# A hybrid decoder step on one NeuronCore: another order of work in the sample group's attention

## Chip, cores and metric

The kernel runs on one core of a Trainium2 chip. The metric is the device time of one execution in microseconds (us), as the median over runs. The five engines are PE (TensorE), DVE (VectorE), ACT (ScalarE), POOL (GpSimd) and SP (SyncE, which here only issues transfers). Each runs its own instruction list in order, and semaphores tie the lists together.

## What is computed

Two layers of a decoder for a prompt of 512 tokens and eight sampled sequences of 4 tokens (32 sample tokens, so T = 544 columns). Each layer projects a normalised input, runs three mixers (GLA, mLSTM, differential attention), gates and merges their outputs, and then runs a SwiGLU feed-forward block and an embedding step. The part that matters here is the sample group's attention over a paged cache, and the merge:

```
past_k = cache_k[l][page_table]; past_v = cache_v[l][page_table]   # 8 sequences x 2 pages of 128 keys
s = where(k_pos <= q_pos, q . [past_k, k] / sqrt(d), -inf)          # 4 heads x 2 queries each
a = softmax(s);  w = a[first] - lam * a[second]
o_d = rmsnorm(w @ [past_v, v]) * (1 - lam_init)

gates = sigmoid(xn @ w_gate)                                        # 1024 -> 3 x 1024
merged = gates0 * (o_a @ w_a) + gates1 * (o_m @ w_m) + gates2 * (o_d @ w_d)
```

## The kernel before

**Weights as chunks and pieces.** Every fp32 product is made of three fp32r products (high x high, low x high, high x low). Weights arrive as chunks of 512 KB in four buffers `raw`, are split into `wH` and `wL` (two buffers each), and are then used by PE. For the merges POOL does the whole split (`both_loop`, L559; L570 and L576), for chunk n only when PE is through with chunk n-2. A chunk's load may start when the low half of chunk n-4 is split (`load_chunk`, L541). A merge of one branch has 12 chunks: four times (gate, gate, branch). `merge_piece` (L1959) cuts a chunk into four pieces of 12 matmuls (L630); 3 x 48 pieces make the three merges of a layer. A piece that begins an output waits for the chunk's `wL` and for the output two before it to be taken out of `G`, which has two places.

**Fills.** PE's list in `attention_pe` (L1776) is written by hand. Its small attention steps wait for other engines, and between them stand `fill(n)`: the next n merge pieces. When the sample attention begins, 62 pieces (0 to 61) have been used. In all, 104 pieces stand ahead of `embed_pe` (L2020), and 40 behind it. Pieces 48 to 95 belong to the second merge, pieces 96 on to the third, which from piece 104 on needs the finished attention output.

**Sample attention.** Two groups g of four sequences. For each group PE turns eight key pages (L1871) with one piece after each, and makes scores (L1876, L1880) after every second page. Then one piece, a wait for the weights `d_es`, three transposes (L1888), one piece, a wait for DVE's reduced weights (`st_red`), and the value products (L1904): 4 matmuls for each of eight value pages, each page behind a wait for its transfer, with a piece after the wait for every second page. Then one piece (behind a wait that the last value product is out, `v_used`), and a transpose of the result (L1912) that waits for DVE's copy `d_o`. ACT copies turned keys (`d_KT`, L1675) and takes the exponentials (L1678); DVE takes the maximum (L1747), scales the weights (L1749 to L1751) and reduces them (L1758, L1761).

**Outputs on DVE and ACT.** `merge_output` (L1925) takes the 16 outputs of each merge out of `G`, in order: a gate's output by L1937, ACT's tanh on it (`gate_sigmoid`, L1920), a branch's output by L1952, which ends by setting `out_taken` (L1954), and its sum by L1955. DVE's list says how many outputs it takes at which place (`outputs(n)`); ACT's says where it does two gates (`gates(2)`).

**SP's queue** (`layer_sp`, L829) mixes, in one order: key pages (`key_pages`, into 4 buffers `d_kr`, page n after page n-4 is turned), value pages (`value_pages`, into 4 buffers `d_V`, page n after page n-4 is used), and weight chunks. After the pages come a wait for the finished attention (`sp_copied`), the loads of `p_tok`, and the other chunks of the third merge.

Of the kernel before, what the change touches and what calls it, by code (L numbers as in the profile page):

```python
# [31 lines left out]
ALU = mybir.AluOpType  # L32
# [10 lines left out]
PT = SEQ // P  # L43
# [61 lines left out]
class Numbers:  # L105
# [22 lines left out]
    "vpage3": 64, "v_used": 16, "qbd_ready": 9, "ss_ps": 8, "ss_nm": 2, "ss_e": 2, "ss_w": 2, "st_ps": 2, "st_red":  # L128
# [11 lines left out]
def program(nc, a, c, o):  # L140
    ctx = ExitStack()
    with ctx:
# [296 lines left out]
        s.qbd_ready, s.ss_ps, s.ss_nm, s.ss_e, s.ss_w = signals("qbd_ready ss_ps ss_nm ss_e ss_w")  # L439
# [382 lines left out]
        def engines_of(layer):  # L822
# [6 lines left out]
            def layer_sp(sp):  # L829
# [129 lines left out]
                key_pages(12)  # L959
                load_next()  # L960
                value_pages(8)
                load_next()
                value_pages(12)
# [3 lines left out]
                for chunk in chunks2[:2]:  # L967
                    merge_load(2, chunk)
                sp.wait_ge(s.sp_copied, past(s.sp_copied) + 2)
# [632 lines left out]
            def attention_act(act, step, gates):  # L1602
# [62 lines left out]
                for g in range(2):  # L1665
                    for j in range(4 * PAGES):
                        n = 4 * PAGES * g + j
                        if n in (3, 5):
                            branch2_high(act, (n - 3) // 2, slice(0, SEQ))
                        act.wait_ge(s.tok_ps, past(s.tok_ps) + TOK["page"] + n + 1)  # L1670
                        if j % PAGES == 0 and n:
                            act.wait_ge(s.ss_ps, past(s.ss_ps) + n // PAGES)
                        if n == 4 * PAGES + 7:
                            gates(2)
                        act.activation(d_KT[:, :, (j % PAGES) * PAGE:(j % PAGES + 1) * PAGE],  # L1675
                                       M[:, 2 + n % 2, :].rearrange("p (h k) -> p h k", h=HEADS), ACT.Copy).then_inc(s.tok_copied, 1)
                    act.wait_ge(s.ss_nm, past(s.ss_nm) + g + 1)
                    act.activation(d_es[:, :], M[:, 0, 0:2 * PAGE + NS], ACT.Exp, bias=d_nm[:, 0:1],  # L1678
                                   accum_out=d_l[:, 0:1]).then_inc(s.ss_e, 1)
                    gates(2)  # L1680
# [9 lines left out]
            def attention_dve(dve, step, outputs):  # L1690
# [41 lines left out]
                for g in range(2):  # L1732
                    if g == 0:
                        outputs(2)
                        for q in range(2):
                            branch2_scaled(dve, q, slice(0, SEQ))
                        outputs(2)
                    else:
                        outputs(4)
                    dve.wait_ge(s.ss_ps, past(s.ss_ps) + 4 * (g + 1))  # L1740
                    if g == 0:
                        dve.wait_ge(s.e_ready, past(s.e_ready) + 2 * PT * HEADS)
                        dve.wait_ge(s.w_ready, past(s.w_ready) + PT * HEADS)
                        dve.wait_ge(s.kstore, past(s.kstore) + 16 * 5)
                        step(dve.memset(d_wTz[:, :], 0.0))
                        step(dve.memset(d_wTn[:, :, :], 0.0))
# [3 lines left out]
                    step(dve.tensor_tensor(d_rc[:, 0:1], d_rc[:, 0:1], lam[:, 6:7], ALU.mult))  # L1750
                    dve.tensor_scalar(d_es[:, :], d_es[:, :], d_rc[:, 0:1], None, ALU.mult).then_inc(s.ss_w, 1)  # L1751
# [10 lines left out]
                    branch2_low(dve, step, g, slice(0, SEQ))  # L1762
                    outputs(2)
# [12 lines left out]
            def attention_pe(pe, fill):  # L1776
# [84 lines left out]
                for g in range(2):  # L1861
# [34 lines left out]
                    for j in range(4):  # L1896
                        for pg in range(PAGES):
                            n = PAGES * (4 * g + j) + pg
                            pe.wait_ge(s.vpage[n % 4], past(s.vpage[n % 4]) + 16 * (n // 4 + 1))
                            if pg:  # L1900
                                fill(1)
# [11 lines left out]
                fill(2 * 48 - fill.n)  # L1913
# [3 lines left out]
                fill(4)  # L1917
# [339 lines left out]
            def layer_pe(pe):  # L2257
# [18 lines left out]
                fill(4)  # L2276
# [245 lines left out]
```

## Time and profile before

| | us |
|---|---|
| median of 3 runs (2323.2 to 2330.46) | 2327.76 |
| the profiled execution, its own time | 2324.61 |
| span of the profiled execution | 2322.8 |

| engine | busy, us (share of the span) | instructions |
|---|---|---|
| PE | 2247.9 (97%) | 17964 |
| DVE | 995.6 (43%) | 1254 |
| ACT | 666.3 (29%) | 1004 |
| POOL | 1135.9 (49%) | 765 |

The span runs from the first to the last instruction; about 2 us of the execution's own time lie around it. In the rows below, "x12" is the number of instructions of a group, and the bracket at the end of a timeline row is the engine's idle time before it and what ended that. A column of PE's granted clock tells 1.00 for the full 2.4 GHz.

### The profile page before, as it was taken

How to read it: one execution, taken by the hardware profiler on the slowest of the kernel's cores; microseconds unless marked ns; L12 is line 12 of the kernel's file. 1: busy time of each engine (PE TensorE's matmuls, PEld its weight loads, DVE VectorE, ACT ScalarE, POOL GpSimd, SP SyncE). 2: the span in 40 equal slices, each digit the busy share in tenths (PEclk: the TensorE clock that was granted, in tenths of full speed). 3: DMA queues.
4: the chain of work that ended last, by engine and by line, in shares of the span. 5: the costliest groups of instructions: out<-in, count | busy, mean ns of one | idle time of the engine just before them, and what ended most of it. 6: DMA issues, size and time to landing. Idle time of an engine off the chain costs nothing.

```text
span 2322.8 us, 43264 instructions
## 1 busy us (share of the span) xinstructions
PE 2247.9 (97%) x17964; PEld 2158.1 (93%) x17964; DVE 995.6 (43%) x1254; ACT 666.3 (29%) x1004; POOL 1135.9 (49%) x765
## 2 busy tenths in 40 slices
PE   7999999998999999999999999999999999999998
PEld 7989898987999999999998989888889999999997
DVE  3262744642454434312625357265234534442234
ACT  3222214342133222222423031233311422222234
POOL 4464545554744434444546545455456434434444
PEclk9999999999999999999999999999999999999999
DMA  5522316235242332233344241331443332222231
GB/s 140 143 56 71 79 46 131 74 91 148 83 130 84 89 90 82 75 88 100 83 118 101 55 103 46 66 124 43 142 123 114 98 91 84 87 86 76 86 97 57
DMA packets 371675, 213.76 MB, mean 92 GB/s; under 512 B 34338, under 2 KB 356998, under 8 KB 370770
## 3 DMA queue, kind: packets, MB, share of 16 engines
q1 hardware_dynamic: 369714, 205.11, 32.2%
q10 hardware_dynamic: 1824, 6.69, 0.8%
q8 instruction: 103, 1.69, 0.3%
q14 instruction: 34, 0.28, 0.0%
HBM read 195.88 MB, written 15.88 MB: 91 GB/s over the span
## 4 chain that ended last, share of the span: by engine, by line
PE 87%; DVE 5%; POOL 2%; ACT 2%; issue 2%; DMA 1%; SPq 0%; DVEq 0%; POOLq 0%; ACTq 0%
PE G L630 75%; PE M L1799 1%; POOL wL L576 1%; POOL wH L570 1%; PE M L1871 1%; PE M L1830 1%; PE M L717 1%; DMA d_V<-in_cache_v 1%; DVE MG L1955 1%; POOL sq L686 1%; PE M L1286 0%; PE M L737 0%; PE M L1595 0%; PE M L1269 0%; PE M L1318 0%
## 5 line engine op out<-in xcount | busy, mean ns | idle before, releaser
L630 PE MATMUL G<-xH,wH 128*128 128x272 f32 x3616 | 777.1, 296 | 22.7 <-DMA d_V<-in_cache_v 6.6
L630 PE MATMUL G<-xH,wL 128*128 128x272 f32 x3616 | 750.8, 289 | 0.0
L630 PE MATMUL G<-xL,wH 128*128 128x272 f32 x3616 | 749.3, 289 | 0.0
L622 POOL TENSOR_TENSOR wL<-raw,wH 128x1024 fp32r<-128x1024 f32 (+2 forms) x186 | 421.1, 2264 | 586.2 <-ACT wH L2051 290.4
L630 PEld LDWEIGHTS G<-xH,wH 128*128 128x128 f32 x3616 | 569.3, 189 | 55.9 <-issue 29.4
L630 PEld LDWEIGHTS G<-xL,wH 128*128 128x128 f32 x3616 | 571.6, 190 | 0.0
L630 PEld LDWEIGHTS G<-xH,wL 128*128 128x128 f32 x3616 | 568.2, 190 | 0.0
L570 POOL TENSOR_TENSOR wH<-raw,ones 128x512 fp32r<-128x512 f32 x240 | 267.1, 1133 | 482.2 <-PE G L630 476.9
L576 POOL TENSOR_TENSOR wL<-raw,wH 128x512 fp32r<-128x512 f32 x240 | 332.6, 1406 | 9.4
L550 ACT ACTIVATE wH<-raw 128x1024 fp32r<-128x1024 f32 (+2 forms) x116 | 105.7, 911 | 324.6 <-PE G L630 302.9
L2051 ACT ACTIVATE wH<-raw 128x1024 fp32r<-128x1024 f32 x82 | 87.0, 1061 | 325.8 <-PE G L630 325.8
L630 PE MATMUL G<-hidH,wL 128*128 128x272 f32 x704 | 145.7, 288 | 0.0
L630 PE MATMUL G<-hidH,wH 128*128 128x272 f32 x704 | 145.5, 288 | 0.0
L630 PE MATMUL G<-hidL,wH 128*128 128x272 f32 x704 | 145.1, 288 | 0.0
L2005 DVE TENSOR_TENSOR h<-G,h 128x544 f32<-128x544 f32 x32 | 23.2, 725 | 247.9 <-PE G L630 247.9
L2090 DVE TENSOR_TENSOR f_u<-G,rB 128x544 f32<-128x544 f32 x44 | 31.9, 725 | 224.2 <-PE G L630 224.2
L2100 DVE TENSOR_TENSOR hidL<-f_u,hidH 128x544 f32 (+1 forms) x44 | 123.0, 2796 | 0.4 <-DVE hidL L2100 0.4
L555 POOL TENSOR_TENSOR wL<-raw,wH 128x512 fp32r<-128x512 f32 x56 | 80.6, 1461 | 69.3 <-ACT wH L550 69.2
L630 PEld LDWEIGHTS G<-hidH,wH 128*128 128x128 f32 x704 | 110.7, 188 | 0.0
L630 PEld LDWEIGHTS G<-hidL,wH 128*128 128x128 f32 x704 | 110.6, 189 | 0.0
L630 PEld LDWEIGHTS G<-hidH,wL 128*128 128x128 f32 x704 | 109.9, 189 | 0.0
L1937 DVE TENSOR_TENSOR u_g<-G,rB 128x544 f32<-128x544 f32 x48 | 34.6, 720 | 150.2 <-PE G L630 115.8
(366 smaller groups left out, 2780.2 us busy)
## 6 DMA issues: line engine op xcount, KB each, us to landing
raw<-in_w_in SPq DMA_DIRECT2D x72, 512.0 KB, 3.9
raw<-in_w_gate SPq DMA_DIRECT2D x48, 512.0 KB, 4.0
raw<-in_w_ffn_gate SPq DMA_DIRECT2D x44, 512.0 KB, 3.8
raw<-in_w_ffn_up SPq DMA_DIRECT2D x44, 512.0 KB, 3.8
raw<-in_w_branch SPq DMA_DIRECT2D x24, 512.0 KB, 3.6
raw<-in_w_ffn_down SPq DMA_DIRECT2D x32, 384.0 KB, 3.4
raw<-in_w_ffn_down SPq DMA_DIRECT2D x32, 320.0 KB, 3.1
d_kr<-in_cache_k SPq DMA_DIRECT2D x32, 256.0 KB, 2.8
```

The lines of the kernel that those rows point to most:

```text
L550: act.activation(wH[n % SPLIT][:, 0:kb, :], raw[n % RAW][:, 0:kb, :], ACT.Copy).then_inc(s.wh_split, 1)
L555: turned = pool.tensor_tensor(wL[n % SPLIT][:, part, :], raw[n % RAW][:, part, :], wH[n % SPLIT][:, part, :].bitcast(F32), ALU.subtract)
L570: turned = pool.tensor_tensor(wH[n % SPLIT][:, half, :], raw[n % RAW][:, half, :], ones[:, 0:1].unsqueeze(1).to_broadcast([P, KD // 2, P]) ...
L576: turned = pool.tensor_tensor(wL[n % SPLIT][:, half, :], raw[n % RAW][:, half, :], wH[n % SPLIT][:, half, :].bitcast(F32), ALU.subtract)
L622: pool.tensor_tensor(wL[n % SPLIT][:, 0:kb(j), :], raw[n % RAW][:, 0:kb(j), :], wH[n % SPLIT][:, 0:kb(j), :].bitcast(F32), ALU.subtract).t ...
L630: mm = pe.matmul(G[:, slot, half, 0:HALF], w[n % SPLIT][:, wk, :], x[:, xk, half * HALF:(half + 1) * HALF], start=(start and at == 0 and w ...
L686: eng.tensor_tensor(sq[:, 2, :], sq[:, 2, :], sq[:, k % 2, :], ALU.add).then_inc(s.sq_used, 1)
L717: mm = pe.transpose(M[0:n, 2 + (first + i) % 2, m * P:(m + 1) * P], src[:, i * P:i * P + n], ident[:, :])
L1937: dve.tensor_tensor(halves(u), out2(out % 2), halves(rB[:, :]), ALU.mult).then_inc(s.u_lin, 1)
L2051: act.activation(wH[n % SPLIT][:, :, :], raw[n % RAW][:, :, :], ACT.Copy).then_inc(s.wh_split, 1)
L2090: dve.tensor_tensor(halves(f_u[:, u, :]), out2((out + 1) % 2), halves(rB[:, :]), ALU.mult).then_inc(s.out_taken, 1)
L2100: dve.tensor_tensor(lo.rearrange("p o n -> p (o n)"), f_u[:, u, :], hi.rearrange("p o n -> p (o n)").bitcast(F32), ALU.subtract).then_inc( ...
```

## The change

Seven edits, all in the sample attention of both layers:

- PE: a merge piece stands ahead of every value page but the group's first, before the wait for that page's transfer (7 pieces for each group instead of 4, which stood behind the waits). Ahead of the last small product of the attention stands 1 piece instead of 4, and after it 5 in place of 4 + 4. 104 pieces still stand ahead of `embed_pe`.
- SP: `value_pages(8)` goes ahead of `key_pages(12)`. The first two chunks of the third merge go ahead of `value_pages(12)`.
- DVE: the two clears (`d_wTz`, `d_wTn`) go from behind the scores of group 0 to the place before the prompt's scaling (`branch2_scaled`).
- DVE: after the reduced weights of group 0 the next two outputs are taken ahead of `branch2_low`, and one more is taken behind it; group 1 takes what follows, so its take of a gate's output stands ahead of the maximum and not behind the weights.
- ACT: the gates of group 0 go ahead of key page 6, those ahead of page 15 go to page 9, and the last ones behind both groups.
- ACT scales `d_es` by `d_rc` (new `Copy` with a scale, signalled by the new semaphore `ss_r`), which was DVE's L1751.

```diff
@@ layer_sp
                 value_pages(4)
                 load_next()
-                key_pages(12)
-                load_next()
                 value_pages(8)
                 load_next()
-                value_pages(12)
+                key_pages(12)
                 load_next.rest()
                 chunks2 = list(merge_chunks(2))
                 for chunk in chunks2[:2]:
                     merge_load(2, chunk)
+                value_pages(12)
                 sp.wait_ge(s.sp_copied, past(s.sp_copied) + 2)
@@ attention_act
+                        if n in (6, 4 * PAGES + 1):
+                            gates(2)
                         act.wait_ge(s.tok_ps, past(s.tok_ps) + TOK["page"] + n + 1)
...
-                        if n == 4 * PAGES + 7:
-                            gates(2)
...
-                    gates(2)
+                    act.wait_ge(s.ss_e, past(s.ss_e) + g + 1)
+                    act.wait_ge(s.ss_r, past(s.ss_r) + g + 1)
+                    act.activation(d_es[:, :], d_es[:, :], ACT.Copy, scale=d_rc[:, 0:1]).then_inc(s.ss_w, 1)
+                gates(2)
@@ attention_dve
                     if g == 0:
                         outputs(2)
+                        dve.wait_ge(s.e_ready, past(s.e_ready) + 2 * PT * HEADS)
+                        dve.wait_ge(s.w_ready, past(s.w_ready) + PT * HEADS)
+                        dve.wait_ge(s.kstore, past(s.kstore) + 16 * 5)
+                        step(dve.memset(d_wTz[:, :], 0.0))
+                        step(dve.memset(d_wTn[:, :, :], 0.0))
                         for q in range(2):
                             branch2_scaled(dve, q, slice(0, SEQ))
...
                     dve.wait_ge(s.ss_ps, past(s.ss_ps) + 4 * (g + 1))
-                    if g == 0:
...
-                        step(dve.memset(d_wTz[:, :], 0.0))
-                        step(dve.memset(d_wTn[:, :, :], 0.0))
...
-                    step(dve.tensor_tensor(d_rc[:, 0:1], d_rc[:, 0:1], lam[:, 6:7], ALU.mult))
-                    dve.tensor_scalar(d_es[:, :], d_es[:, :], d_rc[:, 0:1], None, ALU.mult).then_inc(s.ss_w, 1)
+                    dve.tensor_tensor(d_rc[:, 0:1], d_rc[:, 0:1], lam[:, 6:7], ALU.mult).then_inc(s.ss_r, 1)
...
-                    branch2_low(dve, step, g, slice(0, SEQ))
-                    outputs(2)
+                    if g == 0:
+                        outputs(2)
+                        branch2_low(dve, step, 0, slice(0, SEQ))
+                        outputs(1)
+                    else:
+                        branch2_low(dve, step, 1, slice(0, SEQ))
+                        outputs(2)
@@ attention_pe
                             n = PAGES * (4 * g + j) + pg
+                            if j or pg:
+                                fill(1)
                             pe.wait_ge(s.vpage[n % 4], past(s.vpage[n % 4]) + 16 * (n // 4 + 1))
-                            if pg:
-                                fill(1)
...
-                fill(2 * 48 - fill.n)
+                fill(1)
                 pe.wait_ge(s.bn_sq, past(s.bn_sq) + 3 * HEADS + 1)
...
-                fill(4)
+                fill(2 * 48 + 8 - fill.n)
@@ layer_pe
                 attention_pe(pe, fill)
-                fill(4)
                 embed_pe(pe)
```

How the lists stand, at three places of layer 0.

PE, value products of group 0, before (`d_V` the value pages, `vpage2` the signal of a page's transfer, L630 a merge piece):

```order
L630 MATMUL G<-xH_91,wL_90 128x272 x2
L1904 MATMUL M<-d_V,d_wTz 16x128 x4
L1904 MATMUL M<-d_V,d_wTz 16x128 [waits vpage2]
L1904 MATMUL M<-d_V,d_wTz 16x128 x3
L630 MATMUL G<-xH_91,wH_88 128x272 [waits vpage3]
L630 MATMUL G<-xH_91,wH_88 128x272
```

PE at the same place in the change (L1909 is what L1904 was):

```order
L630 MATMUL G<-xL_93,wH_88 128x272 x2
L630 MATMUL G<-xH_91,wL_90 128x272 x2
L1909 MATMUL M<-d_V,d_wTz 16x128 [waits vpage1]
L1909 MATMUL M<-d_V,d_wTz 16x128 x3
L630 MATMUL G<-xH_91,wH_88 128x272 x2
```

Two value pages stood side by side, and the wait for the second page of a pair (`vpage3`) stood ahead of the piece. Now a piece stands between any two pages, and it waits for no page.

SP's queue around the last value pages, before (page 11, a chunk, page 12):

```order
L944 TENSOR_LOAD pages [waits v_used]
L944 ISA x2
L945 ISA
L945 DMA d_V<-in_cache_v 128x512
L544 DMA raw_83<-in_w_branch 128x4x256 [waits wl_split]
L944 TENSOR_LOAD pages [waits v_used]
L944 ISA x2
L945 ISA
L945 DMA d_V<-in_cache_v 128x512
```

SP's queue there in the change (key page 15, three chunks, value page 12):

```order
L936 TENSOR_LOAD pages [waits tok_ps]
L936 ISA x2
L937 ISA
L937 DMA d_kr<-in_cache_k 128x512
L544 DMA raw_83<-in_w_branch 128x4x256 [waits wl_split]
L544 DMA raw_84<-in_w_gate 128x8x128 [waits wl_split]
L544 DMA raw_85<-in_w_gate 128x8x128 [waits wl_split]
L944 TENSOR_LOAD pages [waits v_used]
L944 ISA x2
L945 ISA
L945 DMA d_V<-in_cache_v 128x512
```

Value page 11 now stands ahead of the last four key pages, and `raw_84`, `raw_85`, the first two chunks of the third merge, came from behind value page 15 to the place before value page 12.

DVE, group 0 from the prompt's scaling to the weights, before:

```order
L1937 TENSOR_TENSOR u_g<-G,rB 128x544 [waits u_mul,chunk_done]
L1937 TENSOR_TENSOR u_g<-G,rB 128x544 [waits u_lin,u_mul,chunk_done]
L1745 MEMSET d_wTz 128x528 [waits u_lin,w_ready,kstore,e_ready,ss_ps]
L1746 MEMSET d_wTn 32x128 [waits dve_step]
L1747 TENSOR_REDUCE d_nm<-M 128x1 [waits dve_step]
L1749 RECIPROCAL d_rc<-d_l 128x1 [waits ss_e]
L1750 TENSOR_TENSOR d_rc<-d_rc,lam 128x1 [waits dve_step]
L1751 TENSOR_SCALAR d_es<-d_es,d_rc 128x288 [waits dve_step]
L1758 TENSOR_REDUCE d_wTz<-M 128x4x4x4 [waits st_ps]
L1758 TENSOR_REDUCE d_wTz<-M 128x4x4x4 [waits dve_step]
L1761 TENSOR_REDUCE d_wTn<-M 32x4x4x4 [waits dve_step]
L786 TENSOR_TENSOR oL_d<-oraw_d,oH_d 128x2x512 [waits bn_h,bn_o]
```

DVE there in the change (L1748 is what L1747 was, L1957 what L1952 was):

```order
L1741 MEMSET d_wTn 32x128 [waits dve_step]
L780 SCALAR_TENSOR_TENSOR oraw_d<-oraw_d,ghead,rO_d 128x2x512 [waits bn_r,dve_step]
L780 SCALAR_TENSOR_TENSOR oraw_d<-oraw_d,ghead,rO_d 128x2x512 [waits bn_r]
L1942 TENSOR_TENSOR u_g<-G,rB 128x544 [waits u_mul,chunk_done]
L1942 TENSOR_TENSOR u_g<-G,rB 128x544 [waits u_lin,u_mul,chunk_done]
L1748 TENSOR_REDUCE d_nm<-M 128x1 [waits u_lin,ss_ps]
L1750 RECIPROCAL d_rc<-d_l 128x1 [waits ss_e]
L1751 TENSOR_TENSOR d_rc<-d_rc,lam 128x1 [waits dve_step]
L1758 TENSOR_REDUCE d_wTz<-M 128x4x4x4 [waits st_ps]
L1758 TENSOR_REDUCE d_wTz<-M 128x4x4x4 [waits dve_step]
L1761 TENSOR_REDUCE d_wTn<-M 32x4x4x4 [waits dve_step]
L1957 SCALAR_TENSOR_TENSOR u_g<-u_g,G 128x544 [waits first_done,u_sig]
```

The clears went ahead of the scaling, L1751 went to ACT, and the output's product stands where `oL_d` stood.

## Rows read from the trace of the kernel before

**Rows 1.** The page, part 1: busy time of each engine, whole span.

```profile
PE 2247.9 (97%) x17964; PEld 2158.1 (93%) x17964; DVE 995.6 (43%) x1254; ACT 666.3 (29%) x1004; POOL 1135.9 (49%) x765
```

**Rows 2.** Windows, layer 0's groups: span, busy PE, PEld, DVE, ACT, POOL, PEclk, DMA, GB/s.

```profile
486.00:531.00 45.00, 40.83 (x394) 34.77 (x395) 16.81 (x25) 15.81 (x23) 20.90 (x18) 1.00 0.47 142
531.00:571.00 40.00, 34.88 (x367) 30.58 (x366) 9.07 (x18) 8.09 (x15) 18.25 (x16) 1.00 0.44 132
```

**Rows 3.** Waits of PE, both layers: who waited for whom, us, times, longest.

```profile
PE G L630 <- DMA d_V<-in_cache_v: 6.6, 8, 1.3
PE G L630 <- DVEq L1954: 5.0, 4, 1.7
PE M L1888 <- DVE d_es L1751: 3.5, 4, 1.2
PE M L1912 <- DVE d_o L1765: 2.5, 2, 1.3
PE G L630 <- PE M L1904: 1.0, 4, 0.3
```

**Rows 4.** Timeline of PE, layer 0, group 1: start, us, instruction.

```profile
556.01 0.41 PE L1904 MATMUL M<-d_V,d_wTz 128*16 128x128 f32 x8
556.35 0.52 PE L630 MATMUL G<-xH,wH 128*128 128x272 f32 x2
558.04 0.63 PE L1904 MATMUL M<-d_V,d_wTz 128*16 128x128 f32 x16
558.60 0.52 PE L630 MATMUL G<-xH,wH 128*128 128x272 f32 x2
```

**Rows 5.** Chain of waits: eight merge pieces side by side.

```profile
576.63 12.03 PE G L630 x96
```

**Rows 6.** Timeline of DVE, layer 0.

```profile
492.85 2.48 DVE L780 SCALAR_TENSOR_TENSOR oraw_d<-oraw_d,ghead,rO_d 128x1024 f32<-128x1024 f32 x2 [2.62 <-ACT rO_d L1664]
511.55 0.50 DVE L1745 MEMSET d_wTz<- 128x528 f32 x1 [4.74 <-PE M L1880]
512.33 0.46 DVE L1747 TENSOR_REDUCE d_nm<-M 128x1 f32<-128x288 f32 x1
513.84 0.37 DVE L1751 TENSOR_SCALAR d_es<-d_es,d_rc 128x288 f32<-128x288 f32 x1
515.71 1.20 DVE L786 TENSOR_TENSOR oL_d<-oraw_d,oH_d 128x1024 fp32r<-128x1024 f32 x1
517.81 1.58 DVE L1955 TENSOR_TENSOR MG<-MG,u_g 128x544 f32<-128x544 f32 x1
548.17 0.72 DVE L1952 SCALAR_TENSOR_TENSOR u_g<-u_g,G 128x544 f32<-128x544 f32 x1 [9.75 <-ACT u_g L1923]
568.85 0.72 DVE L1937 TENSOR_TENSOR u_g<-G,rB 128x544 f32<-128x544 f32 x1 [9.92 <-PE G L630]
```

**Rows 7.** Timeline of ACT, layer 0.

```profile
481.33 0.62 ACT L1639 ACTIVATE rO_d<-oraw_d 128x512 f32<-128x512 f32 x1
570.69 0.31 ACT L1682 ACTIVATE rO_d<-oraw_d 128x128 f32<-128x128 f32 x1 [0.43 <-DVE oraw_d L1767]
```

**Rows 8.** Transfers of value pages (tile `d_V`), both layers: issue to landing.

```profile
DMA to landing us min/median/max: 2.5/3.1/5.0
```

**Rows 9.** Issues in 565 to 600 us, and SP's timeline there.

```profile
raw<-in_w_branch SPq DMA_DIRECT2D x2, 512.0 KB, 4.1
572.50 0.43 SPq L544 DMA_DIRECT2D raw<-in_w_branch  x1
```

**Rows 10.** Timeline of POOL: one chunk's split, layer 0.

```profile
537.75 2.04 POOL L570 TENSOR_TENSOR wH<-raw,ones 128x512 fp32r<-128x512 f32 x2 [5.13 <-PE G L630]
539.87 2.52 POOL L576 TENSOR_TENSOR wL<-raw,wH 128x512 fp32r<-128x512 f32 x2
```

**Rows 11.** Timeline of PE, layer 0: transposes of `p_tok`, then piece 104.

```profile
588.50 1.53 PE L2025 MATMUL M<-identR,p_tok 128*128 128x128 f32 x10
589.96 0.52 PE L630 MATMUL G<-oH_d,wH 128*128 128x272 f32 x2
```

More of the change, by code:

```diff
@@ L127 @@
     "pv_copied": 16, "page0": 64, "page1": 64, "page2": 64, "page3": 64, "vpage0": 64, "vpage1": 64, "vpage2": 64,
-    "vpage3": 64, "v_used": 16, "qbd_ready": 9, "ss_ps": 8, "ss_nm": 2, "ss_e": 2, "ss_w": 2, "st_ps": 2, "st_red":
+    "vpage3": 64, "v_used": 16, "qbd_ready": 9, "ss_ps": 8, "ss_nm": 2, "ss_e": 2, "ss_w": 2, "ss_r": 2, "st_ps": 2, "st_red":
     2, "sp_ps": 2, "sp_sb": 2, "sp_tok": 2, "sp_copied": 2, "u_lin": 24, "u_sig": 24, "first_done": 12, "u_mul": 24,
@@ L436, in program @@
         s.vpage1, s.vpage2, s.vpage3, s.v_used = signals("vpage1 vpage2 vpage3 v_used")
-        s.qbd_ready, s.ss_ps, s.ss_nm, s.ss_e, s.ss_w = signals("qbd_ready ss_ps ss_nm ss_e ss_w")
+        s.qbd_ready, s.ss_ps, s.ss_nm, s.ss_e, s.ss_w, s.ss_r = signals("qbd_ready ss_ps ss_nm ss_e ss_w ss_r")
         s.st_ps, s.st_red, s.sp_ps, s.sp_sb, s.sp_tok, s.sp_copied = signals("st_ps st_red sp_ps sp_sb sp_tok sp_copied")
@@ L1740, in attention_dve @@
                     dve.wait_ge(s.ss_ps, past(s.ss_ps) + 4 * (g + 1))
-                    if g == 0:
-                        dve.wait_ge(s.e_ready, past(s.e_ready) + 2 * PT * HEADS)
-                        dve.wait_ge(s.w_ready, past(s.w_ready) + PT * HEADS)
-                        dve.wait_ge(s.kstore, past(s.kstore) + 16 * 5)
-                        step(dve.memset(d_wTz[:, :], 0.0))
-                        step(dve.memset(d_wTn[:, :, :], 0.0))
                     dve.tensor_reduce(d_nm[:, 0:1], M[:, 0, 0:2 * PAGE + NS], AX.X, ALU.max, negate=True).then_inc(s.ss_nm, 1)
```

## The prediction

> **What bounds the kernel now.** First the page's busy times: PE is busy 97% of the span, no other engine but PE's own weight loads over half [rows 1]. Its work is fixed, so a change of order can give back only time in which PE stands still. Next the windows of the two groups of the sample attention in layer 0: PE is busy 40.83 of 45 us and 34.88 of 40, idle 9.3 us in all, at a granted clock of 1.00 [rows 2]. Then PE's waits by who ended them [rows 3]. These five lines belong to the sample attention alone and hold both layers: value pages' transfers 6.6, `out_taken` from DVE 5.0, the scaled weights `d_es` 3.5, the copy `d_o` 2.5, and 1.0 for PE's wait for its own last product, 18.6 us together. That is the ceiling, 0.8% of the time.
>
> **The change part by part.** 0.3% of the time, 7.0 us, is about what a measurement of this kernel can tell from no change.
>
> *Transfers, 6.6 us.* Page n+4 is asked for when page n is used. Before, two pages stood side by side, so that page n+4 was wanted after two pieces, and the wait stood ahead of the piece that could have hidden it. A page and a piece take 0.34 us (556.01 to 556.35) and 1.69 us (556.35 to 558.04) [rows 4], 2.03 us. In the change four such pairs, 8.1 us, lie between the use of page n and the wait for page n+4; the transfer takes 3.1 us at the median and 5.0 at most [rows 8], and SP under 1 us to read the page number and issue. All 6.6 us go, if SP is free. On SP page 4 to 7 have one chunk behind them, then pages 8 to 11; the raw buffers of all these chunks are free by then, since POOL splits a chunk in 4.6 us (537.75 to 542.39) [rows 10] and each load waits only for the split four chunks earlier. Key pages 12 to 15 now stand behind value page 11, which is asked for at the end of group 0, and they are wanted at the earliest when key page 8 has been turned, a piece later. So they lose nothing. The third merge's first two chunks wait for splits that begin at the fourth piece of group 0's values and the piece behind them; value page 12 behind these loads is asked for some 15 us later.
>
> *`out_taken`, 5.0 us.* In group 0 the first piece between the values needs the product (L1952) that stood behind the 1.20 us of `oL_d` (515.71) [rows 6]. It now stands ahead of it, so it is out about when PE has made the first page's product. In group 1 DVE had waited 9.75 us until 548.17 for ACT's gates, which stood ahead of key page 15 [rows 6]; at page 9 they come six pages, some 12 us, earlier. DVE's take that they need is the first thing after group 0's result. The copy of key page 9 behind them on ACT waits for PE in any case, and two gates take less than the 2 us from page to page. All 5.0 us go.
>
> *`d_o`, 2.5 us.* DVE stood in the take of a gate's output whose pieces were just done (568.85, after 9.92 us of idling) [rows 6], with `d_o` behind it. With seven pieces between the values that output is complete at the second of them, and the two outputs on DVE's list end three pieces before `d_o` is asked for. All 2.5 us go.
>
> *`d_es`, 3.5 us.* The clears held the maximum from 511.55 to 512.33, 0.78 us [rows 6], in group 0 only. They go into DVE's 2.62 us of idling before the scaling [rows 6] and cost nothing there; without that cover they would put 0.7 us before a scaling that PE does not wait for yet. The scaling took 0.37 us on DVE (513.84) [rows 6]. On ACT no row has 288 columns from SBUF; 128 columns take 0.31 and 512 take 0.62 [rows 7]. I take 0.44 by a straight line, and 0.03 for the signal to another engine, so 0.1 us dearer per group. Net 0.68 us won in each group 0. In group 1 the same 0.1 is set against a maximum that had come about 0.1 late behind outputs: zero. So 1.4 of the 3.5 us go; some 0.5 us a group stays. The 1.0 us for `v_used` stays.
>
> *What the added pieces cost.* Six more pieces a layer stand alone between small products. A piece in a row of eight costs 12.03/8 = 1.50 us [rows 5], one between products 1.69 [rows 4]: 3 x 0.19 a group. Eight single pages take 8 x 0.34; before there were two single ones and three pairs of 0.56 (558.04 to 558.60) [rows 4]: 0.36 more. That is 0.92 us a group, 3.7 us in four groups. Nothing hides it, since it is PE's own time.
>
> *What stands behind.* Let S be the moment at which the attention's last column is stored, 570.69 [rows 7]. The loads of `p_tok` and the third merge's third chunk wait for it on SP. That chunk is issued at 572.50, S + 1.8, and lands 4.1 us later [rows 9], S + 5.9; POOL's split makes that S + 10.5, or S + 11.1 if VectorE's work slows it. Before, PE reached `p_tok`'s transposes at 588.50 [rows 11], S + 17.8, with 12 pieces before them. Six of those are used earlier now, 9.0 us, so PE comes at S + 8.8, and piece 104, which needs the chunk, at S + 10.25 (1.46 us on, rows 11). Before, that piece came at S + 19.3, some 8 us behind its chunk; this cover is gone, and PE waits 0.25 to 0.85 us. I take 0.3 a layer, 0.6 in all; ends 0 and, with the longest transfer of rows 8 in place of 4.1, 3.5. The Trainium skill, SBUF — State Buffer, section The DMA setup-cost knee, gives a transfer as about 2 us and its bytes at 436 GB/s; for 512 KB that would be an estimate of 3.2 us, the chunk would be there in time, and the sum below would be 0.6 us better. The measured 4.1 us decides here, because other loads go through the same queue.
>
> **Sum.** 6.6 + 5.0 + 2.5 + 1.4 = 15.5 us won, 3.7 + 0.6 lost: 11.2 us. The profiled execution has 2324.6 us, 3.2 below the median of the three runs; it would come to 2313.4. Against the median, 2327.8 - 11.2, I say 2316.5.
>
> **Rivals.**
>
> *POOL becomes the bound of the values* (about 2322, so no change that can be told). A chunk of four pieces lasts four pairs, 8.1 us, and POOL may start only when the chunk two before is done: 4.6 us of work in 8.1. Against it speaks that cover of 3.5 us. For it speaks 517.81, where an L1955 took 1.58 us and not the 0.72 of L1952 of the same size [rows 6]: DVE and POOL hold each other up when their work meets, and the change puts four such DVE steps together behind group 0's reduced weights, beside POOL's split. It decides once a split lasts over 8.1 us; 1.4 us a group would be 5.6. The Trainium skill, SBUF — State Buffer, section Who interferes with whom, says a VectorE instruction with two SBUF inputs and a GpSimd instruction that reads SBUF exclude each other for a whole instruction; by that rule L1955, L1955 and `oL_d` would each stop POOL once. Those three, at 0.7, 0.7 and 1.2 us, add 2.6 us to the split and stay below the cover. Chance 0.13.
>
> *The transfers' waits stay* (about 2323). If SP comes late to pages 4 to 7, say behind a chunk that waits for its buffer, the 6.6 us stay and 4.6 are won. Against it speaks the order on SP, in which nothing slow stands ahead. Chance 0.07.
>
> *Piece 104 waits for its chunk* (slower, about 2335). The one place where a cover of 8 us was given up is the load behind `sp_copied`. It decides the sign when the chunk is split later than S + 10.25 + 5.9 us, so that two layers lose the 11.8 won otherwise; for 2335 it would have to be 9.5 us late in each, a transfer of 13 us and not 4.1. `p_tok`'s 512 KB and two more chunks are in flight with it, which speaks for it; rows 8 and 9 show nothing over 5.0. Chance 0.06, with other slips of order on ACT, whose gates now stand ahead of key pages.
>
> **How the numbers follow.** The forecast has 0.74, and most of its own range, 2311 to 2321 (a gain of 15 to 7), lies over 0.3% below the median. Low end: all 15.5 us won, the stall at piece 104 gone, pieces at no extra cost and nothing lost to noise would be 2312; the runs shown lie up to 4.6 us below the median, so 2310. High end: the two "no change" rivals reach 2323, so 2324; only the slower rival and a little below 2310 are left out. Faster by over 0.3%: 0.74 x 0.95 and a tenth of the rest, 0.73. Within: 0.20. Slower: 0.07.
>
> **What would show it.** In PE's waits the lines for `d_V`, for L1954 and for `d_o` gone or below 0.5 us each, the one for `d_es` at about 2 us, PE idle about 1.5 us in each group. In PE's timeline a page and a piece every 2.0 us with no bracket. In POOL's and PE's timelines a wait of under 1 us at piece 104. Wrong would be: brackets before the value products that name `d_V`, a bracket that names POOL's `wL` between them, or several us at piece 104. If PE idles less as said and the time is still within 0.3%, the idle time has come back behind piece 104.

## The result, and the profile after

| | us |
|---|---|
| before, median of 7 runs (2319.94 to 2330.46) | 2322.8 |
| the change, median of 7 runs (2307.18 to 2313.18) | 2309.87 |
| ratio, 95% interval | 0.9936, 0.9923 to 0.9949 |
| profiled execution of the change: own time, span | 2308.81, 2307.0 |

The change is 12.9 us faster by the medians (11.2 were forecast). The ratio is that of the record and not the quotient of the two medians, which is 0.9944. Engine work is what it was; the page's busy times of the change, beside [rows 1]:

```profile
PE 2246.7 (97%) x17964; PEld 2154.0 (93%) x17964; DVE 997.3 (43%) x1250; ACT 668.2 (29%) x1008; POOL 1139.2 (49%) x765
```

What the attention gave back is read between two marks of each layer: the start of the prompt's last statistics, ahead of the two groups, and the start of piece 104, the first that needs the attention's result. PE's timeline of the kernel before (the layer-0 end is in [rows 11]):

```profile
486.05 3.67 PE L1858 MATMUL M<-rO_d,ones 128*128 128x512 f32 x8 [0.59 <-DVE oraw_d L1718]
...
1626.03 3.67 PE L1858 MATMUL M<-rO_d,ones 128*128 128x512 f32 x8 [0.59 <-DVE oraw_d L1718]
...
1730.79 0.52 PE L630 MATMUL G<-oH_d,wH 128*128 128x272 f32 x2
```

PE's timeline of the change: the same marks, the value products of group 0 (L1909), and `p_tok`'s transposes (L2030):

```profile
482.32 3.67 PE L1863 MATMUL M<-rO_d,ones 128*128 128x512 f32 x8 [0.58 <-DVE oraw_d L1720]
...
512.15 0.41 PE L1909 MATMUL M<-d_V,d_wTz 128*16 128x128 f32 x8
512.49 0.52 PE L630 MATMUL G<-xH,wH 128*128 128x272 f32 x2
...
514.20 0.41 PE L1909 MATMUL M<-d_V,d_wTz 128*16 128x128 f32 x8
...
578.70 1.53 PE L2030 MATMUL M<-identR,p_tok 128*128 128x128 f32 x10
...
580.31 0.52 PE L630 MATMUL G<-oH_d,wH 128*128 128x272 f32 x2
...
1616.41 3.67 PE L1863 MATMUL M<-rO_d,ones 128*128 128x512 f32 x8 [0.59 <-DVE oraw_d L1720]
...
1714.91 0.52 PE L630 MATMUL G<-oH_d,wH 128*128 128x272 f32 x2 [0.61 <-POOL wL L576]
```

Before, the two stages last 589.96 - 486.05 = 103.91 us and 104.76; in the change 97.99 and 98.50. They are 12.2 us shorter together. From the first stage's end to the second's start it is 1036.07 and 1036.10 us: nothing moved there. The spans differ by 15.8; the other 3.7 us lie ahead of the first mark (486.05 against 482.32), in code that the change does not touch, so the stages and not the spans of two executions are the measure of the change. 12.2 of 2322.8 us is a ratio of 0.9948.

PE's waits in the change, beside [rows 3] (who waited for whom, us, times, longest):

```profile
PE G L630 <- POOL wL L576: 6.8, 9, 1.5
...
PE M L1893 <- ACT d_es L1681: 2.5, 4, 0.7
...
PE G L630 <- PE M L1909: 0.7, 4, 0.2
```

POOL's `wL` has one wait and 0.7 us more than before (6.1, 8 times): piece 104 of layer 1, above. The lines for `d_V`, for `out_taken` in these stages and for `d_o` are gone. The wait for the weights `d_es`, 3.5 us before, is 2.5: 0.53 in each group 0 (1.22 before) and 0.73 in each group 1 (0.50 before). Windows of the groups of layer 0, beside [rows 2]: PE is idle 1.93 us of 85, where it was 9.29.

```profile
486.00:531.00 45.00, 43.98 (x435) 38.92 (x435) 14.90 (x22) 13.83 (x22) 21.25 (x18) 1.00 0.54 165
531.00:571.00 40.00, 39.09 (x397) 34.27 (x396) 10.27 (x19) 8.21 (x16) 21.26 (x18) 1.00 0.33 96
```

DVE's timeline of the change: a clear in idle time, the maximum right after the scores, steps that meet POOL's split (beside [rows 6]), and the copy `d_o`, for which DVE now idles 5.82 us until PE's product is there:

```profile
486.90 0.50 DVE L1740 MEMSET d_wTz<- 128x528 f32 x1 [0.39 <-DVE MG L1960]
...
507.67 0.46 DVE L1748 TENSOR_REDUCE d_nm<-M 128x1 f32<-128x288 f32 x1 [4.60 <-PE M L1885]
...
512.11 1.52 DVE L1960 TENSOR_TENSOR MG<-MG,u_g 128x544 f32<-128x544 f32 x1
...
515.09 1.40 DVE L1960 TENSOR_TENSOR MG<-MG,u_g 128x544 f32<-128x544 f32 x1 [0.50 <-DVE u_g L1957]
516.71 2.00 DVE L786 TENSOR_TENSOR oL_d<-oraw_d,oH_d 128x1024 fp32r<-128x1024 f32 x1 [0.22 <-DVE MG L1960]
...
527.05 0.29 DVE L1770 COPY d_o<-M 128x128 f32<-128x128 f32 x1 [5.82 <-PEq L1914]
```

ACT's timeline, the scaling that came from DVE, and the instruction whose start is the prediction's S (beside [rows 7]); then SP's issue of the third merge's third chunk (beside [rows 9]):

```profile
509.24 0.54 ACT L1681 ACTIVATE d_es<-d_es,d_rc 128x288 f32<-128x288 f32 x1 [0.49 <-DVE d_rc L1751]
...
569.91 0.31 ACT L1684 ACTIVATE rO_d<-oraw_d 128x128 f32<-128x128 f32 x1 [11.38 <-DVE oraw_d L1772]
```

```profile
570.88 0.42 SPq L544 DMA_DIRECT2D raw<-in_w_branch  x1
```

POOL's timeline, a split beside those DVE steps, and the split of the third merge's third chunk (beside [rows 10]):

```profile
512.01 2.52 POOL L570 TENSOR_TENSOR wH<-raw,ones 128x512 fp32r<-128x512 f32 x2 [3.37 <-PE G L630]
514.61 3.01 POOL L576 TENSOR_TENSOR wL<-raw,wH 128x512 fp32r<-128x512 f32 x2
...
575.62 2.04 POOL L570 TENSOR_TENSOR wH<-raw,ones 128x512 fp32r<-128x512 f32 x2 [5.72 <-DMA raw<-in_w_branch]
577.74 2.52 POOL L576 TENSOR_TENSOR wL<-raw,wH 128x512 fp32r<-128x512 f32 x2
```

And the value pages' transfers, issue to landing, beside [rows 8]:

```profile
DMA to landing us min/median/max: 2.5/2.8/4.5
```

### The profile page after: what moved, and what is told of

It reads as the page before. It is cut to its first block, busy times and chain, and to the rows that moved or that the text cites. A ratio compares the mean times of both kernels' runs of the same rounds, so it can differ in the third digit from the quotient of the medians.

```text
span 2307.0 us, 43266 instructions
## 1 busy us (share of the span) xinstructions
PE 2246.7 (97%) x17964; PEld 2154.0 (93%) x17964; DVE 997.3 (43%) x1250; ACT 668.2 (29%) x1008; POOL 1139.2 (49%) x765
## 4 chain that ended last, share of the span: by engine, by line
PE 87%; DVE 5%; POOL 3%; ACT 2%; issue 2%; SPq 0%; DMA 0%; DVEq 0%; POOLq 0%; ACTq 0%
PE G L630 75%; POOL wL L576 1%; POOL wH L570 1%; PE M L1804 1%; PE M L1876 1%; PE M L1835 1%; PE M L717 1%; POOL sq L686 1%; PE M L1909 0%; PE M L1285 0%; DVE MG L1960 0%; PE M L737 0%; PE M L1594 0%; PE M L1268 0%; PE M L1317 0%
## 5 line engine op out<-in xcount | busy, mean ns | idle before, releaser
L630 PE MATMUL G<-xH,wH 128*128 128x272 f32 x3616 | 776.6, 296 | 10.6 <-POOL wL L576 6.2
L630 PE MATMUL G<-xH,wL 128*128 128x272 f32 x3616 | 750.3, 289 | 0.0
L630 PE MATMUL G<-xL,wH 128*128 128x272 f32 x3616 | 748.1, 288 | 0.0
L630 PEld LDWEIGHTS G<-xH,wH 128*128 128x128 f32 x3616 | 568.5, 189 | 43.4 <-issue 26.1
L630 PEld LDWEIGHTS G<-xL,wH 128*128 128x128 f32 x3616 | 570.4, 189 | 0.0
L630 PEld LDWEIGHTS G<-xH,wL 128*128 128x128 f32 x3616 | 567.2, 190 | 0.0
L576 POOL TENSOR_TENSOR wL<-raw,wH 128x512 fp32r<-128x512 f32 x240 | 334.2, 1413 | 9.4
L630 PE MATMUL G<-hidH,wL 128*128 128x272 f32 x704 | 145.7, 288 | 0.0
L630 PE MATMUL G<-hidH,wH 128*128 128x272 f32 x704 | 145.5, 288 | 0.0
L630 PE MATMUL G<-hidL,wH 128*128 128x272 f32 x704 | 145.1, 288 | 0.0
L630 PEld LDWEIGHTS G<-hidH,wH 128*128 128x128 f32 x704 | 110.7, 188 | 0.0
L630 PEld LDWEIGHTS G<-hidL,wH 128*128 128x128 f32 x704 | 110.6, 189 | 0.0
L630 PEld LDWEIGHTS G<-hidH,wL 128*128 128x128 f32 x704 | 109.9, 189 | 0.0
```

The lines of the kernel that those rows point to most:

```text
L576: turned = pool.tensor_tensor(wL[n % SPLIT][:, half, :], raw[n % RAW][:, half, :], wH[n % SPLIT][:, half, :].bitcast(F32), ALU.subtract)
L630: mm = pe.matmul(G[:, slot, half, 0:HALF], w[n % SPLIT][:, wk, :], x[:, xk, half * HALF:(half + 1) * HALF], start=(start and at == 0 and w ...
```

## The experiments

The theory: PE's idle time in the two stages is given back (15.4 us by the waits) and about 3 us of it lost again to pieces that stand alone and to piece 104; nothing else changed. The rivals: the gain is partly a difference of executions; one of the edits does all of it (the queue's order, or the bare swap of piece and wait) and others are idle or harmful. "Stages" below is the sum of the two: 208.67 before, 196.49 in the change. Where a kernel has one profiled execution only, its stages and waits are read and not its time, since executions of one kernel differ by 10 us and more. In the diffs "..." stands for lines left out, and ";" joins lines.

### The same kernel again, twice

> The changed kernel once more, unaltered, beside the kernel before, to get the size of the effect from more runs. My theory (PE's idle time in the two groups of the sample attention is given back, and nothing else): the two stages were 5.92 and 6.26 us shorter in the two traces, so the difference is 12.2 us, ratio 0.9948, within 0.9938 to 0.9958. Rival (a further 3 to 4 us came from elsewhere in the program, as the difference of the two profiled spans, 15.8 us, would have it): ratio 0.9932. Rival (the gain is less, and the first runs of the changed kernel were lucky): 0.996 or more.

> The changed kernel once more, beside the better version on the same chip. My theory: stages 196.5 to 196.6 us, ratio to the kernel before 0.9948 within 0.9938 to 0.9958, as the two traces before this had it. Rival (the first result's 0.9936 is the true one): 0.994 or less.

Measured: 2312.86 us (6 runs), ratio 0.9956, 0.9939 to 0.9972, stages 196.62; and 2310.95 us (5 runs), ratio 0.9941, 0.9923 to 0.9959, stages 195.98. All three intervals of the change hold the 0.9948 that the stages give. A rival's 0.9932 lies outside the first interval here, not outside the second, and 0.9941 does not tell the theory of the second run from its rival (0.994 or less). Over the three sessions the change has a median of 2310.9 us in 18 runs. The scatter goes with the granted clock: runs at a mean of 0.995 have medians of 2308.4 (the change, 5 runs) and 2321.4 (before, 4 runs), runs at 0.990 of 2316.6 (2) and 2330.2 (8). At the same clock the difference is about 13 us, of which the stages account for 12.2. The stretch between the two stages, always the same code, took 1036.10, 1032.13 and 1035.01 us in the three profiled executions of the change.

The stages themselves differ by 0.6 us, and the second run's 195.98 misses its expected 196.5 to 196.6: piece 104's wait comes and goes. From the first of `p_tok`'s transposes to piece 104 it is 1.46 us without a wait [rows 11]; in the three executions of the change it is 0.08 to 0.86 us more (0.15 and 0.69, 0.10 and 0.86, 0.23 and 0.08 in layers 0 and 1). So a difference in stages of under 0.7 us in a single execution tells nothing unless a wait goes with it.

### Scaling on VectorE again

```diff
-act.activation(d_es[:, :], d_es[:, :], ACT.Copy, scale=d_rc[:, 0:1]).then_inc(s.ss_w, 1)
...
+dve.tensor_scalar(d_es[:, :], d_es[:, :], d_rc[:, 0:1], None, ALU.mult).then_inc(s.ss_w, 1)
```

> The changed kernel with the scaling of the weights on VectorE again. My theory: on ScalarE it takes 0.53 us where VectorE took 0.37, and PE waits for it in all four groups, so this part of the change is a loss: PE's wait for the weights falls from 2.5 us to 1.8, and the time by 0.7 us (the span of each of the two stages by 0.3 to 0.4). Rival (ScalarE frees VectorE for what follows): the wait falls, but 0.3 us or more comes back at a later wait of PE, stage unchanged or longer.

Measured: 2311.87 us, ratio 0.9949, 0.9932 to 0.9966; stages 196.99, the wait for the weights 3.4 us and not 1.8. Both expectations miss: the wait itself grew. The timeline of this kernel, layer 0, groups 0 and 1:

```profile
513.35 0.37 DVE L1749 TENSOR_SCALAR d_es<-d_es,d_rc 128x288 f32<-128x288 f32 x1
...
553.67 2.56 POOL L576 TENSOR_TENSOR wL<-raw,wH 128x512 fp32r<-128x512 f32 x2
...
553.83 1.27 DVE L1749 TENSOR_SCALAR d_es<-d_es,d_rc 128x288 f32<-128x288 f32 x1
```

In group 0 POOL is idle and the scaling takes 0.37. In group 1 POOL's L576 began 0.16 us earlier, and the same scaling takes 1.27 us, until about the end of the first of POOL's two instructions (553.67 + 1.28 = 554.95, against 555.10). PE's wait for the weights is 0.30 in each group 0 and 1.41 in each group 1, beside 0.53 and 0.73. So ScalarE loses about 0.2 us in each group 0 and saves about 0.7 in each group 1. The Trainium skill, SBUF — State Buffer, section Who interferes with whom, says that a `tensor_scalar` can run in a mode in which VectorE and GpSimd lock each other out for a whole instruction, the first to issue winning; the 1.27 us agrees.

### The clears late again

```diff
 outputs(2)
...
-step(dve.memset(d_wTz[:, :], 0.0))
-step(dve.memset(d_wTn[:, :, :], 0.0))
 for q in range(2):
     branch2_scaled(dve, q, slice(0, SEQ))
...
 dve.wait_ge(s.ss_ps, past(s.ss_ps) + 4 * (g + 1))
+if g == 0:
...
+    step(dve.memset(d_wTz[:, :], 0.0))
+    step(dve.memset(d_wTn[:, :, :], 0.0))
```

> The changed kernel with the two clears back behind the scores of group 0. My theory: they hold the maximum for 0.78 us in group 0 of each layer; PE's wait for the weights grows from 2.5 us to about 4.0 and each of the two stages by 0.7 to 0.8 us, 1.6 us in all. Rival (VectorE is late there for another reason, such as an output that it takes ahead of the maximum): each stage by under 0.3 us.

Measured in one profiled execution: stages 197.82, 1.3 longer; the wait for the weights, from this kernel's list of PE's waits:

```profile
PE M L1894 <- ACT d_es L1681: 4.4, 4, 1.4
```

It grew by 1.9 us (1.5 were expected), 0.53 to 1.44 in a group 0; piece 104's wait was only 0.3 us in this execution, and that hides part of it in the stages. The clears cost a little more there than the 0.78 us of their rows.

### The swap of piece and wait alone

```diff
 # on the kernel before
+if pg:
+    fill(1)
 pe.wait_ge(s.vpage[n % 4], past(s.vpage[n % 4]) + 16 * (n // 4 + 1))
-if pg:
-    fill(1)
```

> The kernel before with one edit on PE: the piece of every second value page stands ahead of the wait for the page and not behind it; still 4 pieces a group, no other edit. My theory (what hid the transfers is a piece in front of the wait; pieces between all pages are not needed for most of it): the wait for d_V falls from 6.6 us to between 1 and 3, the rest being the second page of a pair, which is asked for about 1 us behind the first; the two stages get shorter by 3.5 to 5.5 us together, ratio about 0.998. Rival (a piece between every two pages is needed, because a pair asked for at one time lands too late): d_V keeps 4 us or more and the stages win under 2.5 us. Rival (the move on the transfer queue did it): d_V keeps 6 us.

Measured: 2320.53 us, ratio 0.9978, 0.9962 to 0.9994; stages 206.91, only 1.8 shorter, though the waits for transfers fell by 3.3 us. The stages are those of the first rival (under 2.5 us won); the 3.3 us of waits left lie between the theory's 1 to 3 and the rival's 4. PE's waits, then PE's timeline of layer 1, then two windows there (PEclk is the third number from the end):

```profile
PE M L1904 <- DMA d_V<-in_cache_v: 3.3, 4, 2.0
```

```profile
1703.16 0.41 PE L1904 MATMUL M<-d_V,d_wTz 128*16 128x128 f32 x8 [2.03 <-DMA d_V<-in_cache_v]
...
1706.34 0.63 PE L1904 MATMUL M<-d_V,d_wTz 128*16 128x128 f32 x8
```

```profile
1695.00:1705.00 10.00, 7.97 (x90) 6.61 (x89) 0.72 (x1) 0.66 (x1) 4.55 (x4) 0.94 0.58 168
1705.00:1715.00 10.00, 8.57 (x66) 7.65 (x65) 2.51 (x5) 2.25 (x3) 4.57 (x4) 0.89 0.46 134
```

The swap takes away half of the 6.6 us of waits for transfers. Two pages still stand side by side without a piece between them, and when the second is late, PE stops with nothing in front of it: 2.03 us here. Behind that stall the granted clock fell to 0.89 in a stretch of 10 us (a mean; the levels are 1.2 and 2.4 GHz), and eight matmuls took 0.63 us and not 0.41. In the two windows (0.06 + 0.11) x 10 = 1.7 us of the full clock are missing, and 3.3 - 1.7 is close to the 1.8 us won. Layer 0 of this kernel, whose longest stall is 1.65 us, kept 1.00 and is 2.15 us shorter than before. The rest went in the change, where a piece stands between any two pages.

### The queue's order for keys and values back

```diff
-value_pages(8); load_next(); key_pages(12); load_next.rest()
+key_pages(12); load_next(); value_pages(8); load_next.rest()
```

> The changed kernel with key pages 12 to 15 ahead of value pages 8 to 11 on the transfer queue again (the third merge's two chunks stay ahead of value page 12). My theory: the move of the keys is worth nothing, since both find their buffers in time: PE's waits in the two stages and their length (97.9 to 98.0 and 98.5 to 98.7 us) stay within 0.3 us. Rival (value pages 8 to 11 come late behind keys that wait for their buffers): waits for d_V of 1 us or more in group 1, stages longer by as much.

Measured in one profiled execution: stages 196.78, no wait for `d_V`, so the move of the keys is worth nothing for the transfers. The waits did not stay within 0.3 us, though: the one for the weights was 3.2 us and not 2.5, because of one DVE step in layer 1, and the stages hide it, since piece 104 there waited 0.2 us and not 0.7. Timelines of POOL and DVE there:

```profile
1681.85 2.04 POOL L570 TENSOR_TENSOR wH<-raw,ones 128x512 fp32r<-128x512 f32 x2 [1.79 <-DMA raw<-in_w_branch]
...
1683.05 0.85 DVE L1751 TENSOR_TENSOR d_rc<-d_rc,lam 128x1 f32<-128x1 f32 x1
```

A product of one column took 0.85 us (0.16 in the change) and ended as POOL's instruction ended, at 1683.9. POOL had waited 1.79 us for its chunk, where in the change it waited for PE. In this one execution the queue's order acts only through POOL's phase.

### The low half ahead of the outputs

```diff
-outputs(2); branch2_low(dve, step, 0, slice(0, SEQ)); outputs(1)
+branch2_low(dve, step, 0, slice(0, SEQ)); outputs(2); outputs(1)
```

> The changed kernel with the low half of the prompt's result (oL_d) ahead of the two outputs behind group 0's reduced weights on VectorE, as it stood before. My theory: the first piece that begins an output among the values then waits for the product behind oL_d, 0.87 us in each layer as in the kernel before; beside the split of a chunk oL_d takes 2.0 us and not 1.2, so up to 1.7 us: out_taken comes back with 0.9 to 1.7 us a layer, each stage longer by as much. Rival (the early place of the gates alone removed that wait): no out_taken wait, stages within 0.3 us.

Measured in one profiled execution: stages 198.33, 1.8 longer, and this line in PE's waits, 0.87 in each layer:

```profile
PE G L630 <- DVEq L1959: 1.7, 2, 0.9
```

It is the wait of the kernel before in group 0, to the hundredth; `oL_d` took 1.20 us here, not the 2.0 of the expectation. VectorE's order there is what removed it.

### The gates early, alone

```diff
 # on the kernel before
-if n == 4 * PAGES + 7:
+if n == 4 * PAGES + 3:
     gates(2)
```

> The kernel before with one edit on ScalarE: the two gates that stood ahead of key page 15 stand ahead of key page 11; nothing else moved. My theory: of the out_taken wait of 5.0 us the two times 1.65 in the groups 1 go, the two times 0.87 in the groups 0 stay, and nothing else changes: 1.7 us left, the two stages 3.3 us shorter together (208.7 to 205.4). Rival (another wait takes its place: the key copies come behind the gates, or the d_V waits grow because SP is asked earlier): stages shorter by under 2 us.

Measured in one profiled execution: stages 207.5, only 1.2 shorter: the rival's number. PE's waits:

```profile
PE G L630 <- DMA d_V<-in_cache_v: 7.2, 8, 1.7
...
PE M L1888 <- DVE d_es L1751: 4.8, 4, 1.2
...
PE G L630 <- DVEq L1954: 1.7, 2, 0.9
```

The 3.3 us of `out_taken` went, as my theory had it, but 1.3 came back in the wait for the weights, 0.6 in the transfers and 0.5 in a new wait for ACT's key copies (`d_KT`, 0.27 in each layer). The first is POOL again: with DVE's maximum earlier, its scaling (L1751) fell beside L576 and took 1.27 us in each group 1. Timelines of POOL and DVE in this kernel, layer 0:

```profile
547.99 2.51 POOL L576 TENSOR_TENSOR wL<-raw,wH 128x512 fp32r<-128x512 f32 x2
...
549.40 1.27 DVE L1751 TENSOR_SCALAR d_es<-d_es,d_rc 128x288 f32<-128x288 f32 x1
```

In the change, with the scaling on ScalarE and a piece between any two pages, none of the three comes back. The gates back at page 15 in the change were not tried: PE would then wait, ahead of page 15, for an output that VectorE takes only after those gates.

### The chunk ahead

```diff
 value_pages(12)
+merge_load(2, chunks2[2])
 sp.wait_ge(s.sp_copied, past(s.sp_copied) + 2)
...
-for chunk in chunks2[2:]:
+for chunk in chunks2[3:]:
```

> The changed kernel with only the third chunk of the third merge loaded ahead of the wait for the finished attention. My theory: piece 104's wait for the chunk's low half is 0.15 and 0.61 us in the two layers of the changed kernel; it goes, each stage shorter by as much, 0.8 us together, and nothing else changes. Rival (the load that comes earlier takes rate from the last value pages, or POOL's split moves against VectorE's small steps): another wait of 0.5 us or more appears.

Measured in one profiled execution: stages 195.71, 0.8 shorter than in the change's first trace and 0.3 shorter than in its shortest, and no wait at piece 104. In this kernel and the three below, all with this edit, the piece starts 1.46 or 1.47 us after the first of `p_tok`'s transposes in all eight stages. The edit takes the wait away; how much that is worth differs from execution to execution.

### Better versions

All three have the edit just shown. Ahead of the wait for the weights (`ss_w`) the first has two pieces in place of one:

```diff
-fill(1)
+fill(2)
```

and the second has them in group 1 only:

```diff
-fill(1)
+fill(1 + g)
```

> The changed kernel with two further edits: two pieces and not one between the scores and the wait for the weights in both groups, and the third chunk of the third merge loaded ahead of the wait for the finished attention. My theory (what is left of PE's idle time in the stages is the wait for the weights, 2.5 us, and piece 104's wait for its chunk, 0.8 us): both go, the two stages fall from 196.5 to about 193.3 us, ratio to the kernel before 0.9933 against 0.9948 for the changed kernel. Rival (the pieces used earlier bring the next output ahead of VectorE, so that out_taken comes back): an out_taken wait of 1 us or more, the stages at 195 us or above.

> As the better version, but with the second piece ahead of the wait for the weights in group 1 only. My theory: the wait of 0.53 us of each group 0 stays (1.1 us), the two of 0.73 in the groups 1 and the 0.8 us of piece 104 go: stages 194.3 us. Rival: if the second piece in group 0 is what brings out_taken back, this one is the shorter of the two.

Measured: the first has 2319.76 us, ratio 0.997, 0.9957 to 0.9982, stages 202.55; the second, in one profiled execution, 2305.64 us, stages 193.8. PE's waits, PE's timeline (a stall in group 0 and one behind the attention) and two windows of the first:

```profile
PE G L630 <- DVEq L1960: 6.1, 4, 1.8
```

```profile
518.20 0.49 PE L630 MATMUL G<-xH,wH 128*128 128x272 f32 x2 [1.80 <-DVEq L1960]
...
521.08 0.63 PE L1910 MATMUL M<-d_V,d_wTz 128*16 128x128 f32 x8
...
580.90 0.49 PE L630 MATMUL G<-xH,wH 128*128 128x272 f32 x2 [1.09 <-DVEq L1960]
```

```profile
510.00:520.00 10.00, 8.20 (x73) 7.58 (x72) 3.72 (x9) 1.73 (x4) 6.37 (x7) 0.95 0.36 108
520.00:530.00 10.00, 10.00 (x99) 7.69 (x98) 3.45 (x3) 0.00 (x0) 3.27 (x4) 0.88 0.28 81
```

One piece too early in group 0 brings PE to an output that VectorE has not taken, 1.80 us in each layer; with both pieces used earlier the same happens behind the attention, 1.09 and 1.42 us. That is 6.1 us of `out_taken` for 2.5 us of the weights' wait. And as in the swap, the granted clock fell behind the stall in group 0; (0.05 + 0.12) x 10 = 1.7 us of the full clock are missing in these two windows, and layer 1 lost as much (0.83 in 1655 to 1665 us). In group 1 alone the same piece costs nothing. To that the last kernel adds the scaling on VectorE in group 0, where POOL is idle:

```diff
 # on top of the second; ScalarE's scaling and its waits stand behind "if g:" (not shown)
-dve.tensor_tensor(d_rc[:, 0:1], d_rc[:, 0:1], lam[:, 6:7], ALU.mult).then_inc(s.ss_r, 1)
+if g:
+    dve.tensor_tensor(d_rc[:, 0:1], d_rc[:, 0:1], lam[:, 6:7], ALU.mult).then_inc(s.ss_r, 1)
+else:
+    step(dve.tensor_tensor(d_rc[:, 0:1], d_rc[:, 0:1], lam[:, 6:7], ALU.mult))
+    dve.tensor_scalar(d_es[:, :], d_es[:, :], d_rc[:, 0:1], None, ALU.mult).then_inc(s.ss_w, 1)
```

> The changed kernel with three further edits: a second piece ahead of the wait for the weights in group 1 only; the third chunk of the third merge loaded ahead of the wait for the finished attention; the scaling of the weights on VectorE again in group 0 (0.37 us there) and on ScalarE in group 1, where VectorE would stand behind a POOL instruction (1.27 us). My theory: the wait for the weights falls from 2.5 us to 0.6, piece 104 waits no more, no out_taken wait: stages 193.3 us, 3.2 below the changed kernel's 196.5, ratio to the kernel before 0.9934. Rival (VectorE's scaling meets a POOL instruction in group 0 too, or the time does not follow the stages): stages at 194.3 or more, ratio 0.994 or more.

Measured: 2309.19 us (6 runs) beside 2326.27 us (11 runs), ratio 0.9927, 0.9915 to 0.9939; stages 193.38. What is left of the wait for the weights:

```profile
PE M L1899 <- DVE d_es L1757: 0.6, 2, 0.3
```

It is the best version by its stages, 3.1 us below the change's first trace; its interval overlaps those of the change, so by times alone the two are not told apart.

## Why the prediction came out as it did

The mechanism, the place and the sign were right. The predicted 11.2 us are 12.2 in the stages. No single edit does it: the swap alone gave 1.8 us and the early gates alone 1.2. Two parts have no run of their own, the moves that freed `d_o` and the place of the third merge's first two chunks on SP; for `d_o` the trace speaks, for the chunks nothing does.

*Transfers, 6.6 us.* Right. A page and a piece take 514.20 - 512.15 = 2.05 us (2.03 said), no page is waited for, and the swap alone shows that half of it hangs on more than the place of the wait. The move of the keys was said to lose nothing, and no page waited.

*`out_taken`, 5.0, and `d_o`, 2.5 us.* Right; the kernel with the low half first brings back group 0's part of `out_taken`, and DVE reaches `d_o` 5.82 us before the product. The chance that POOL becomes the bound was weighed by the right event: L1960 took 1.52 us and `oL_d` 2.00, and POOL's split 512.01 to 517.62, 5.6 us. That is 1.0 longer than [rows 10], not 2.6, and within the 8.1 us. The rest of the price fell on VectorE: its three steps took 1.52, 1.40 and 2.00 us, 2.3 more than their 0.72, 0.72 and 1.20 elsewhere.

*`d_es`, "1.4 of the 3.5 us go".* 1.0 went. "I take 0.44 by a straight line" and the 0.03 for the signal were the step: ACT took 0.54 and began 0.10 us after DVE's product, so the way over ScalarE is 0.2 us dearer than VectorE's, not 0.1. In group 0 the wait still fell by 0.69, as said (0.68), because the maximum came 0.9 us nearer to the scores and not 0.78: two errors that offset. In group 1 it grew by 0.23 where "zero" was said; there the maximum stands behind an output as before. What the prediction did not see is that in the change's order VectorE would have taken 1.27 us in group 1 (the kernel with the scaling on VectorE). That ScalarE was the better place was luck. VectorE's product of one column stays exposed: in the change's group 1 POOL's next instruction starts only 0.04 us after it does, and in the kernel with the keys first it took 0.85 us.

*`v_used`, "The 1.0 us for `v_used` stays".* It fell to 0.7.

*Added pieces, 3.7 us.* Mis-sized. In layer 0 PE idles 7.4 us less in the windows and the stage is 5.9 shorter with 0.15 more at piece 104; 1.3 us are the pieces' price. In both layers, by the waits, 6.6 + 5.0 + 2.5 + 1.0 + 0.3 = 15.4 won, less 0.8 and 12.2, leaves 2.4. Which part of the 3.7 was too dear is not shown.

*Piece 104, 0.6 us.* 0.15 and 0.61 in the first trace (0.69 by the starting times), 0.8 together, and 0.3 to 1.0 over the three executions. With S = 569.91 PE came to `p_tok` at 578.70, S + 8.8 as said, and POOL began at S + 5.7 (S + 5.9 was said) and was done at S + 10.35; the piece started at S + 10.4. That the time fits so well has luck in it: the chunk was issued at S + 1.0 and not S + 1.8, and it was there 4.7 us later and not 4.1. That the wait is for this chunk is shown by the kernels that load it earlier.

**Where it was off.** The first median, 2309.87, lies 0.13 us below the range, and 6.6 us below the 2316.5. In the sum the term that was mis-sized is the price of the added pieces, 2.4 us and not 3.7; with the smaller slips beside it the sum was 1.0 us too low. The larger step that failed is the anchor: "Against the median, 2327.8 - 11.2, I say 2316.5". Three runs had made that median; with four more it was 2322.8, which is 5.0 of the 6.6 us; 1.0 is the sum, and the rest scatter. Neither is the median of the kernel before: in all its 60 runs on record it is 2325.7, from 2317.0 to 2330.5. So the anchor was 2.1 us high, the seven runs happened to be 2.9 us fast, and that the result lies just outside the range and not just inside is chance: the 18 runs of the change have 2310.9. The low end failed with it: "would be 2312; the runs shown lie up to 4.6 us below the median, so 2310" took less than half of a scatter that it had just named. The profiled execution had the better anchor: 2313.4 was said of it, 2308.81 measured, and 3.7 of these 4.6 us lie ahead of the stage.

## What to carry to other kernels

Put independent work ahead of a wait and not behind it, and between any two waits of a kind; but the piece that is moved has needs of its own, and one piece too early turned a gain into a stall. Reckon the cost of a move of small steps by the phase in which they then meet the other engines: the early gates, the swap and the scaling here were worth something else alone than together. And anchor a forecast of half a per cent on stages of the trace, with a range that holds the whole scatter of the runs.

## What the runs showed of the hardware

A VectorE step of 0.37 us took 1.27 when it was issued 0.13 to 0.16 us after a POOL instruction had begun, one of 0.16 took 0.85; all ended within 0.2 us of the end of POOL's instruction. PE's granted clock fell in stretches of 10 us behind single stalls of 1.80 and 2.03 us (0.88 and 0.89), so that the stages lost more than the stall: in the version with two pieces they are 6.1 us longer than in the change, with waits that account for some 3. ACT's scaled copy of 288 columns in SBUF took 0.534 to 0.539 us, between 0.31 for 128 and 0.62 for 512 [rows 7], but nearer to the long one than a line has it.
